# Activations for the gathered-row products kept in two PSUM banks, six row buffers, and a reordered head

## The chip, the cores and the metric

The kernel runs on one core of a Trainium2 chip. The metric is the device time of one launch in microseconds; lower is better.

## The reference, cut to what matters

Two token streams pass two trunk layers: a prompt of 128 tokens and a sample of 256 tokens, which also reads cached context. All arrays are float32, the model width is 1024. One layer is:

```
h = rmsnorm(x) * (1 + scale) + shift            # scale, shift, gate from a modulation matmul of c
z = h @ w_in        # columns: conv 768 | mla 416 | retention q,k,v,g 1024 | pool 256
mix = concat(gated conv, latent attention, retention, pooling) @ w_out
x = x + gate1 * mix
h = rmsnorm(x) * (1 + scale2) + shift2
q = h @ w_q;  s = q . subkeys                   # 8 heads, two halves, 128 keys each
eidx, gates = top 16 of the 16 x 16 best pairs, per head   # 128 experts of 16384 for each token
a = einsum('td,tkd->tk', h, u_tab[eidx])        # 128 u rows of 1024 floats for each token
y = einsum('tk,tkd->td', gates * gelu(a), v_tab[eidx])     # and 128 v rows
x = x + gate2 * y
```

After layer two a last rmsnorm gives y_prompt and y_sample; the latent cache and the retention state of the prompt are outputs too.

## The kernel before, in words

A tile is 128 tokens, one to a partition. There are six passes of the expert stage, t = 0 to 5: the prompt tile and the two sample tiles in layer one (0, 1, 2), and the same in layer two (3, 4, 5). A pass has 128 picks, and for each pick GpSimd (POOL) issues two indirect DMAs: one brings the u row of each token (128 rows of 4 KB, 512 KB) into one of five u buffers, the other brings the v row into one of five v buffers (`SLOTS`, `fetch_u`, `fetch_v`, lines 2085 to 2111). POOL's program is only this: `u(n)`, `v(n-4)`, `u(n+1)`, `v(n-3)` and so on, 1536 fetches, in front of each the wait for the buffer of five picks before to be free.

The picks are worked off in 192 groups of four. VectorE (DVE) multiplies each u row with the token's activations h2 and sums (L2029: both inputs lie in SBUF, the product is written over the u row and thrown away); ScalarE (ACT) takes the gelu of the four sums (L1507); DVE multiplies with the gates (L2034); ACT builds a diagonal matrix per row (L1518) and TensorE (PE) adds diag x v row into the two banks `ysum` (L1133). Some v rows, 222 of 768, are added by DVE instead (L2022); `shares` and `VECTOR_SHARE` choose them from estimated loads.

All other work is put between the groups. `schedule()` writes one order of stages for all engines, and each stage is cut into beats (`beats`), each with a weight and with the PSUM banks it fills. `along(t, ...)` deals the beats into the gaps between the groups of pass t so that the highest estimated load of a gap is as low as can be. So the engines each run one program in this same order: gap, group, gap, group, with PE's matmuls for group i-1 at the place of group i. `plan()` hands out the PSUM banks of the beats in turn from a ring of six; a matmul waits until the bank's last tenant is read out. `ysum` takes the other two banks.

The head is what comes ahead of the first group: modulation rows and columns (`modrow`, `modcol`), the first norm (`ln`), the input projection (`project`, stage "in"), the four mixers, `out`, the second norm, the query (`q`, L1099) and the scores, and `topk`, whose first half (`picked_ready`, L1962) lets POOL start. The second norm's beat three transposes hT back to token rows (L835) and copies them into `h2` (L1267). The projection computes conv and retention q, k by feature (L856: out is features x tokens, one matmul chain per 128 features) and the other columns by token (L849). ACT copies each out of PSUM.

Weights come as 2 MB blocks in the order of `BLOCKS` into a ring of two (`weight`, L725): block n waits until the last matmul on block n-2. SyncE (SP) issues them in program order together with the small constants (L737 to L743), which now stand behind block 4.

## Time and profile before

| what | value |
|---|---|
| median of the 3 timed runs | 2802.88 us (2790.49 to 2806.47) |
| time of the profiled execution | 2779.58 us |
| its span, first to last instruction | 2777.6 us |
| mean granted TensorE clock | 0.861 |
| busy share of PE, DVE, ACT, POOL | 68%, 63%, 19%, 62% |
| bytes moved by DMA, mean rate | 939.93 MB, 338 GB/s |
| of it by POOL's gathers | 805.40 MB, 77.6% of the DMA engines' time |
| first gather issued at | 215.06 us |

Busy is the time that instructions run. An engine can be at its limit well below 100%, where each instruction is followed by issue time in which it does nothing. Views used below: the page (busy shares and the chain of work that ended last), busy time in stretches, groups of instructions, the list of instructions in order of time, and waits. DMA share is the mean busy share of the core's 16 DMA engines; it can exceed 1 a little, since packets overlap.

### The profile page before, as it was taken

How to read it: one execution, taken by the hardware profiler on the slowest of the kernel's cores; microseconds unless marked ns; L12 is line 12 of the kernel's file. 1: busy time of each engine (PE TensorE's matmuls, PEld its weight loads, DVE VectorE, ACT ScalarE, POOL GpSimd, SP SyncE). 2: the span in 40 equal slices, each digit the busy share in tenths (PEclk: the TensorE clock that was granted, in tenths of full speed). 3: DMA queues.
4: the chain of work that ended last, by engine and by line, in shares of the span. 5: the costliest groups of instructions: out<-in, count | busy, mean ns of one | idle time of the engine just before them, and what ended most of it. 6: DMA issues, size and time to landing. Idle time of an engine off the chain costs nothing.

```text
span 2777.6 us, 20118 instructions
## 1 busy us (share of the span) xinstructions
PE 1896.3 (68%) x5650; PEld 920.6 (33%) x5650; DVE 1754.8 (63%) x3801; ACT 532.0 (19%) x1330; POOL 1722.2 (62%) x1540
## 2 busy tenths in 40 slices
PE   6868877676667554686767676767666776565665
PEld 4446444432222222263342253435222222222222
DVE  1236757675787645546779546876767776555555
ACT  3221331211121101212122113212112111111111
POOL 0004656666677655656767745776777777777775
PEclk9989988888989866797889788888989999889888
DMA  8737968999899999899999898898999999999997
GB/s 295 272 127 271 384 238 296 352 360 393 324 331 354 384 399 375 304 350 367 356 388 359 326 353 326 301 392 314 350 340 352 357 354 373 335 373 366 375 373 298
DMA packets 299877, 939.93 MB, mean 338 GB/s; under 512 B 34132, under 2 KB 48632, under 8 KB 299768
## 3 DMA queue, kind: packets, MB, share of 16 engines
q0 software_dynamic: 221184, 805.40, 77.6%
q1 hardware_dynamic: 76520, 131.25, 13.1%
q10 hardware_dynamic: 2064, 2.00, 0.2%
q8 instruction: 47, 0.77, 0.1%
q14 instruction: 62, 0.51, 0.1%
HBM read 936.55 MB, written 2.00 MB: 338 GB/s over the span
## 4 chain that ended last, share of the span: by engine, by line
POOL 29%; DMA 23%; PE 19%; issue 13%; DVE 10%; ACT 2%; SPq 2%; another core or an unknown queue 1%; ACTq 0%; DVEq 0%; POOLq 0%
POOL vbuf L2087 16%; POOL ubuf L2087 14%; DMA vbuf<-in_peer_v_dram,eidx 9%; PE ysum L1133 8%; DMA ubuf<-in_peer_u_dram,eidx 7%; DMA wring<-in_w_mod_dram 3%; DMA wring<-in_w_in_dram 3%; DVE ubuf L2029 3%; DVE acc L2022 2%; PE bank L856 2%; PE bank L849 2%; PE bank L790 2%; SPq L742 1%; PE bank L1099 1%
## 5 line engine op out<-in xcount | busy, mean ns | idle before, releaser
L1133 PE MATMUL ysum<-vbuf,diag 128*128 128x512 f32 x2184 | 1203.6, 690 | 506.8 <-DMA vbuf<-in_peer_v_dram,eidx 379.6
L2029 DVE CUSTOM_DVE_ANT_0 ubuf<-ubuf,h 128x1024 f32<-128x1024 f32 x768 | 920.4, 1225 | 517.1 <-DMA ubuf<-in_peer_u_dram,eidx 469.2
L2087 POOL DMA_INDIRECT ubuf<-in_peer_u_dram,eidx x768 | 836.5, 1089 | 626.2 <-issue 223.5
L2087 POOL DMA_INDIRECT vbuf<-in_peer_v_dram,eidx x768 | 885.5, 1153 | 412.0 <-issue 200.7
L1133 PEld LDWEIGHTS ysum<-vbuf,diag 128*128 128x128 f32 x2184 | 438.1, 217 | 1224.4 <-DMA vbuf<-in_peer_v_dram,eidx 716.6
L2022 DVE SCALAR_TENSOR_TENSOR acc<-vbuf,coef,acc 128x1024 f32<-128x1024 f32 x216 | 277.2, 1283 | 70.0 <-DMA vbuf<-in_peer_v_dram,eidx 57.0
L1507 ACT ACTIVATE act_dot<-dot 128x4 f32<-128x4 f32 x192 | 39.5, 205 | 1343.6 <-DVE dot L2029 1010.2
L1518 ACT ACTIVATE diag<-ident,coef 128x128 f32<-128x128 f32 x546 | 186.8, 393 | 312.2 <-DVE coef L2034 207.5
L856 PE MATMUL bank<-hT,wring 128*128 128x128 f32 (+1 forms) x640 | 117.5, 347 | 36.5 <-DMA wring<-in_w_in_dram 36.5
L849 PE MATMUL bank<-wring,hT 128*128 128x256 f32 (+2 forms) x320 | 113.3, 511 | 18.9 <-ACTq L1262 18.9
L856 PEld LDWEIGHTS bank<-hT,wring 128*128 128x128 f32 x640 | 105.1, 206 | 52.3 <-DMA wring<-in_w_in_dram 39.3
L790 PE MATMUL bank<-wring,cond 128*32 128x512 f32 x384 | 72.6, 896 | 61.6 <-DMA wring<-in_w_mod_dram 54.8
L1099 PE MATMUL bank<-hT,wring 128*128 128x128 f32 (+1 forms) x512 | 88.3, 334 | 0.0
L849 PEld LDWEIGHTS bank<-wring,hT 128*128 128x128 f32 x320 | 63.8, 201 | 65.6 <-issue 42.3
L1084 PE MATMUL bank<-wring,hT 128*128 128x512 f32 x192 | 85.5, 599 | 0.0
L1099 PEld LDWEIGHTS bank<-hT,wring 128*128 128x128 f32 x512 | 80.1, 198 | 9.5 <-issue 2.9
L2034 DVE TENSOR_TENSOR coef<-act_dot,gates 128x4 f32<-128x4 f32 x192 | 30.5, 159 | 64.5 <-ACT act_dot L1507 60.7
L1608 DVE TENSOR_TENSOR modc<-bank,cols 128x8 f32<-128x8 f32 x24 | 4.0, 167 | 105.8 <-PE bank L801 100.5
L2029 DVE DVE_READ_ACCUMULATOR2_ANT dot<- 128x1 f32 x768 | 62.5, 81 | 0.0
L1901 DVE MAX8 scratch<-scratch 128x8 f32<-128x128 f32 (+1 forms) x144 | 36.6, 324 | 38.0 <-ACTq L1483 34.8
L1507 ACT ACT_TABLE_LOAD x40 | 51.3, 1283 | 18.5 <-DVE dot L2029 12.6
L1084 PEld LDWEIGHTS bank<-wring,hT 128*128 128x128 f32 x192 | 37.5, 196 | 48.1 <-issue 48.1
(189 smaller groups left out, 1244.1 us busy)
## 6 DMA issues: line engine op xcount, KB each, us to landing
wring<-in_w_mod_dram SPq DMA_DIRECT2D x24, 2048.0 KB
wring<-in_w_in_dram SPq DMA_DIRECT2D x12, 2048.0 KB
wring<-in_w_out_dram SPq DMA_DIRECT2D x8, 2048.0 KB
wring<-in_peer_w_q_dram SPq DMA_DIRECT2D x8, 2048.0 KB
ubuf<-in_peer_u_dram,eidx POOLq DMA_INDIRECT x768
vbuf<-in_peer_v_dram,eidx POOLq DMA_INDIRECT x768
wring<-in_w_in_dram SPq DMA_DIRECT2D x8, 1024.0 KB
wring<-in_w_in_dram SPq DMA_DIRECT2D x4, 1664.0 KB
```

The costliest lines, as they stand in the source:

```text
L790: mm = pe.matmul(ps[g:g + 32, :], cond[:, 2 * k:2 * k + 32], w[:, k, :], start=(k < 4), stop=(k >= 4))
L849: mm = pe.matmul(ps[:, 0:n], hT[:, k, cc], w[:, k, c0:c0 + n], start=(k == 0), stop=(k == DC - 1))
L856: mm = pe.matmul(ps[:, 0:T], w[:, k, c0:c0 + P], hT[:, k, span(PROJ[m])], start=(k == 0), stop=(k == DC - 1))
L1084: mm = pe.matmul(ps[:, :], yT[:, k, cc], w[:, k, :], start=(k == 0), stop=(k == DC - 1))
L1099: mm = pe.matmul(ps[:, 0:T], w[:, k, P * i:P * i + P], hT[:, k, span(TILES[m])], start=(k == 0), stop=(k == DC - 1))
L1133: mm = pe.matmul(ysum[:, b, :], diag[:, (n - 1) % DIAGS, :], vbuf[:, pick % SLOTS, 512 * b:512 * b + 512], start=first and r == rows[0], s ...
L1507: act.activation(act_dot[:, :], dot[:, :], ACT.Gelu_apprx_tanh).then_inc(gelu_done, 1)
L1518: act.activation(diag[:, (n - 1) % DIAGS, :], ident[:, :], ACT.Copy, scale=coef[:, i % 2, r:r + 1]).then_inc(diag_built, 1)
L1901: each(lambda k: dve.max(vals[k][:, 0:8], src[k]))
L2022: dve.scalar_tensor_tensor(out=acc[:, :], in0=vbuf[:, n % SLOTS, :], scalar=coef[:, i % 2, r:r + 1], in1=acc[:, :], op0=ALU.mult, op1=ALU. ...
L2029: dve.tensor_tensor_reduce(ubuf[:, n % SLOTS, :], ubuf[:, n % SLOTS, :], h2[:, XBUF[t], :], 1.0, 0.0, ALU.mult, ALU.add, dot[:, r:r + 1]). ...
L2087: pool.indirect_dma_start(buf[:, n % SLOTS, :], None, rows, bass.IndirectOffsetOnAxis(eidx[:, t % 2, p:p + 1], 0))\
```

## The change

- `h2_bank`: two of the six ring banks become the home of the current pass's activations. At the start of each pass ACT copies h2 into them (two copies of 512 columns, behind the waits for the last tenants and, from pass 1 on, for the last u product of the pass before), and DVE's u products read them there instead of in SBUF. From the first group on the ring of the other work has four banks.
- Six u and six v buffers in place of five. Their SBUF comes from `mrow`, which moves into v buffer 0 or hT, and from `inn`, which shares `qpT`.
- The projection computes all columns by token, 512 wide; conv and retention q, k are copied to SBUF by ACT (`by_token`), transposed by PE and copied again. Its beats' weights change, and with them the dealing of passes 2 and 3. DVE no longer copies rk.
- Head: blocks 5 and 6 are issued ahead of the small constants; `logs`, `rms`, `keys` and `decay` are dealt behind the fourth and later beats of the first projection; the transposes and copies that make h2 of tile 0 come behind query and scores.

```diff
-SLOTS = G + 1
+U_SLOTS = G + 2
+V_SLOTS = G + 2
 NG = PICKS // G
 DIAGS = 4
 
 TAIL = 2
 IN_HEAD = 6
+IN_FIRST = 3
+FIRST_BLOCKS = 7
...
+def projection(m):
+
+    ts = PROJ[m]
+    got = [("zm", t) for t in ts] + [("wide", m, "conv", t) for t in ts]
+    for old, new in (("conv", "mixed"), ("mixed", "qk")):
+        for t in ts:
+            got += [("turn", m, old, t), ("wide", m, new, t)]
+    for t in ts:
+        got += [("turn", m, "qk", t), ("rvg", t)]
+    return got
+
+
+PARTS = ["conv", "mixed", "qk"]
+TURNED = {"conv": 4, "mixed": 2, "qk": 4}
+
+
+def staged(m, part, t):
+
+    return (PARTS.index(part) * len(PROJ[m]) + PROJ[m].index(t)) % 4
...
-        got = [(6, [("zm", t)]) for t in ts] + [(1.7 * nt, [("a", m, f)]) for f in range(6)]
-        got += [(3.4, [("zp", t)]) for t in ts] + [(1.7 * nt, [("rqk", m, f)]) for f in range(4)]
-        got += [(3.4, [("rk", m)])] if STREAM[m] == 0 else []
-        return got + [(7, [("rvg", t)]) for t in ts]
+        return [(1.7 if key[0] == "turn" else 5.2, [key]) for key in projection(m)]
...
-    order += [beat for _, beat in beats_of([("logs",), ("rms", 1), ("rms", 2)])]
-    order += side_by_side([("in", 0)], [("decay", 0), ("keys", 0)])
+    project_0 = [beat for _, beat in beats_of([("in", 0)])]
+    side = [beat for _, beat in beats_of([("logs",), ("rms", 1), ("rms", 2), ("keys", 0), ("decay", 0)])]
+    order += project_0[:IN_FIRST]
+    for k, beat in enumerate(project_0[IN_FIRST:]):
+        n = len(project_0) - IN_FIRST
+        order += [beat] + side[len(side) * k // n:len(side) * (k + 1) // n]
     order += side_by_side(mixers(0), mod_stages(0, range(4, 10)) + [("modscale", 0, 2)])
-    order += [beat for _, beat in beats_of([("out", 0), ("ln", 2, 0), ("q", 0), ("score", 0)])]
+    ln_2 = [beat for _, beat in beats_of([("ln", 2, 0)])]
+    order += [beat for _, beat in beats_of([("out", 0)])] + ln_2[:2]
+    order += [beat for _, beat in beats_of([("q", 0), ("score", 0)])] + ln_2[2:]
...
-    ring = 6
+    ring, taken = 6, 2
     order = schedule()
-    bank, blocks, value, total = {}, [], {}, {}
-    n = 0
+    bank, place, blocks, value, total = {}, {}, [], {}, {}
+    uses, at, size = [0] * ring, 0, ring
     for what, i, *_ in order:
         if what == "groups":
+            if size == ring:
+                size, at = ring - taken, 0
             continue
         for key in beats(what)[i][1]:
-            bank[key] = (n % ring, n // ring)
-            n += 1
+            bank[key] = (at, uses[at])
+            place[key] = len(place)
+            uses[at] += 1
+            at = (at + 1) % size
...
-        mrow = sb("mrow", [P, 2, 512])
...
+        by_token = shared.rearrange("p (n c) -> p n c", n=4)
...
-        inn = sb("inn", [P, 2, 2, DEC])
+        inn = shared[:, 0:4 * DEC].rearrange("p (h i n) -> p h i n", h=2, i=2)
...
-        ubuf = sb("ubuf", [P, SLOTS, D])
-        vbuf = sb("vbuf", [P, SLOTS, D])
+        ubuf = sb("ubuf", [P, U_SLOTS, D])
+        vbuf = sb("vbuf", [P, V_SLOTS, D])
...
-        psum = [ctx.enter_context(nc.psum_tensor(f"bank{i}", [P, 512], F32)) for i in range(RING)]
+        psum = [ctx.enter_context(nc.psum_tensor(f"bank{i}", [P, 512], F32)) for i in range(RING - TAKEN)]
+        h2_bank = ctx.enter_context(nc.psum_tensor("h2_bank", [P, TAKEN, 512], F32))
+        psum += [h2_bank[:, i, :] for i in range(TAKEN)]
...
+        def mrow(l, j):
+
+            home = vbuf[:, 0, :] if l == 0 and j < 10 else hT[:, 0:4, :].rearrange("p f n -> p (f n)")
+            return home[:, 512 * (j % 2):512 * (j % 2) + 512]
...
-            for n in range(WSLOTS, 5):
+            for n in range(WSLOTS, FIRST_BLOCKS):
...
+                for key in projection(m):
+                    kind, t = key[0], key[-1]
+                    if kind == "zm":
+                        tokens(key, t, weights("w_in", l, ("zm", last)), LAT)
+                    elif kind == "rvg":
+                        tokens(key, t, weights("w_in", l, ("rvg", last)), 512)
+                    elif kind == "wide":
+                        tokens(key, t, weights("w_in", l, ("wide", m, key[2], last)), 512)
+                    else:
+                        part = key[2]
+                        pe.wait_ge(staged_ready, nth("staged", (m, part, t)))
+                        pe.wait_ge(bank_free[slot(*key)], use(*key))
+                        ps = psum[slot(*key)]
+                        for k in range(TURNED[part]):
+                            mm = pe.transpose(ps[:, P * k:P * k + P], by_token[:, staged(m, part, t), P * k:P * k + P], ident[:, :])
+                        mm.then_inc(bank_filled[slot(*key)], 1)
...
+                    elif kind == "wide":
+                        part = key[2]
+                        n = P * TURNED[part]
+                        if part == "mixed":
+                            act.activation(zp[:, i, :], ps[:, n:512], ACT.Copy)
+                        if part == "qk" and STREAM[M_OF[t]] == 0:
+                            act.activation(rk[:, :], ps[:, GROUP_W:512], ACT.Copy)
+                        act.activation(by_token[:, staged(m, part, t), 0:n], ps[:, 0:n], ACT.Copy).then_inc(bank_free[slot(*key)], 1)
+                        act.wait_ge(bank_free[slot(*key)], use(*key) + 1)
+                        act.sem_inc(staged_ready, 1)
...
+                        dst = {"conv": za[:, 0:4, span([t])], "mixed": za[:, 4:6, span([t])], "qk": rqk[:, :, span([t])]}[part]
+                        n = TURNED[part]
+                        act.activation(dst, ps[:, 0:P * n].rearrange("p (k n) -> p k n", k=n), ACT.Copy).then_inc(bank_free[slot(*key)], 1)
...
+                if STREAM[m] == 0:
+                    act.wait_ge(state_stored, 16 * (LAYER[m] + 1))
...
+                if lo == 0:
+                    for b in range(TAKEN):
+                        act.wait_ge(h2_ready, nth("h2", (t, b)))
+                        act.wait_ge(bank_free[RING - TAKEN + b], USES[RING - TAKEN + b] + 1)
+                    if t:
+                        act.wait_ge(u_free, PICKS * t)
+                    for b in range(TAKEN):
+                        act.activation(h2_bank[:, b, :], h2[:, XBUF[t], 512 * b:512 * b + 512], ACT.Copy).then_inc(h2_placed, 1)
...
-                        dve.tensor_tensor_reduce(ubuf[:, n % SLOTS, :], ubuf[:, n % SLOTS, :], h2[:, XBUF[t], :], 1.0, 0.0, ALU.mult, ALU.add,
+                        dve.wait_ge(u_landed[n % U_SLOTS], 16 * (n // U_SLOTS + 1))
+                        dve.tensor_tensor_reduce(ubuf[:, n % U_SLOTS, :], ubuf[:, n % U_SLOTS, :], h2_bank[:, :, :].rearrange("p b n -> p (b n)"), 1.0, 0.0, ALU.mult, ALU.add,
...
-                    for b in range(2):
-                        dve.wait_ge(h2_ready, nth("h2", (t, b)))
+                    dve.wait_ge(h2_placed, TAKEN * (t + 1))
...
-                if n >= SLOTS:
-                    pool.wait_ge(u_free, n - SLOTS + 1)
-                fetch(u_rows, ubuf, u_landed, n)
+                if n >= U_SLOTS:
+                    pool.wait_ge(u_free, n - U_SLOTS + 1)
+                fetch(u_rows, ubuf, u_landed, U_SLOTS, n)
 
             def fetch_v(n):
-                held = n - SLOTS
+                held = n - V_SLOTS
                 if held >= 0 and on_vector(held):
                     pool.wait_ge(v_added, vector_rows(held))
                 elif held >= 0:
                     pool.wait_ge(v_free, tensor_rows(held))
-                fetch(v_rows, vbuf, v_landed, n)
+                fetch(v_rows, vbuf, v_landed, V_SLOTS, n)
```

## Rows read from the trace of the kernel before

**Rows 1.** The page: busy time, and the chain that ended last

```profile
PE 1896.3 (68%) x5650; PEld 920.6 (33%) x5650; DVE 1754.8 (63%) x3801; ACT 532.0 (19%) x1330; POOL 1722.2 (62%) x1540
...
POOL 29%; DMA 23%; PE 19%; issue 13%; DVE 10%; ACT 2%; SPq 2%; another core or an unknown queue 1%; ACTq 0%; DVEq 0%; POOLq 0%
```

**Rows 2.** Stretches: busy us of PE, PEld, DVE, ACT, POOL; clock, DMA share, GB/s

```profile
215.00:2778.00 2563.00, 1746.59 (x4822) 823.55 (x4820) 1693.98 (x3592) 469.10 (x1189) 1722.03 (x1536) 0.86 0.93 348
280.00:300.00 20.00, 20.00 (x72) 13.38 (x71) 15.84 (x34) 5.57 (x11) 14.57 (x15) 1.00 1.03 407
300.00:400.00 100.00, 68.88 (x214) 35.40 (x214) 64.92 (x127) 38.07 (x82) 49.89 (x44) 0.83 0.78 287
960.00:1060.00 100.00, 52.23 (x216) 20.72 (x216) 46.65 (x71) 7.70 (x18) 46.40 (x41) 0.64 1.03 399
2300.00:2700.00 400.00, 252.96 (x460) 93.93 (x460) 226.94 (x364) 44.12 (x141) 298.57 (x278) 0.86 0.97 366
```

**Rows 3.** Groups by form, POOL: busy us, mean ns; idle before and its releasers

```profile
L2087 POOL DMA_INDIRECT vbuf<-in_peer_v_dram,eidx x768 | 885.5, 1153 | 412.0 <-issue 200.7 <-PE ysum L1133 165.0 <-DVE acc L2022 32.7
L2087 POOL DMA_INDIRECT ubuf<-in_peer_u_dram,eidx x768 | 836.5, 1089 | 626.2 <-issue 223.5 <-DVE eidx L1962 214.6 <-DVE dot L2029 188.1
```

**Rows 4.** Instructions in order of time, 2407 to 2415 us (start, duration)

```profile
2407.91 1.28 DVE L1984 TENSOR_TENSOR acc<-acc,bank 128x512 f32<-128x512 f32 x2
...
2408.47 0.93 POOL L2087 DMA_INDIRECT ubuf<-in_peer_u_dram,eidx  x1 [0.31 <-issue]
...
2412.86 1.22 DVE L2029 CUSTOM_DVE_ANT_0 ubuf<-ubuf,h 128x1024 f32<-128x1024 f32 x1
2412.90 1.99 POOL L2087 DMA_INDIRECT vbuf<-in_peer_v_dram,eidx  x1 [0.30 <-issue]
```

**Rows 5.** Groups by form, DVE

```profile
L2029 DVE CUSTOM_DVE_ANT_0 ubuf<-ubuf,h 128x1024 f32<-128x1024 f32 x768 | 920.4, 1225 | 517.1 <-DMA ubuf<-in_peer_u_dram,eidx 469.2 <-issue 21.2 <-remote 11.1
L2022 DVE SCALAR_TENSOR_TENSOR acc<-vbuf,coef,acc 128x1024 f32<-128x1024 f32 x216 | 277.2, 1283 | 70.0 <-DMA vbuf<-in_peer_v_dram,eidx 57.0 <-issue 0.9 <-DVE acc L2022 0.5
...
L1978 DVE TENSOR_TENSOR acc<-ysum,acc 128x512 f32<-128x512 f32 x12 | 7.7, 686 | 1.2 <-PE ysum L1133 1.1
```

**Rows 6.** Waits of POOL: total us, times, longest us

```profile
POOL ubuf L2087 <- DVE dot L2029: 188.1, 44, 10.0
...
POOL vbuf L2087 <- PE ysum L1133: 165.0, 90, 14.9
...
POOL vbuf L2087 <- DVE acc L2022: 32.7, 16, 3.7
```

**Rows 7.** Groups by form, PE: the two ways of projecting

```profile
L856 PE MATMUL bank<-hT,wring 128*128 128x256 f32 x320 | 75.6, 397 | 19.2 <-DMA wring<-in_w_in_dram 19.2
...
L849 PE MATMUL bank<-wring,hT 128*128 128x512 f32 x96 | 43.5, 607 | 0.0
```

**Rows 8.** Instructions in order of time in the head

```profile
28.66 0.58 SPq L737 DMA_DIRECT2D iota<-shape_iota_dram  x1
...
42.67 0.60 SPq L743 DMA_DIRECT2D scratch<-in_peer_subkeys_dram  x1
...
72.68 7.41 PE L856 MATMUL bank<-hT,wring 128*128 128x128 f32 x64 [1.10 <-DMA wring<-in_w_in_dram]
...
166.25 1.97 PE L835 MATMUL bank<-ident,hT 128*128 128x128 f32 x8 [2.80 <-ACTq L1262]
...
215.06 1.07 POOL L2087 DMA_INDIRECT ubuf<-in_peer_u_dram,eidx  x1 [214.61 <-DVE eidx L1962]
```

**Rows 9.** Instructions in order of time round the first group

```profile
219.53 1.22 DVE L2029 CUSTOM_DVE_ANT_0 ubuf<-ubuf,h 128x1024 f32<-128x1024 f32 x1 [4.16 <-DMA ubuf<-in_peer_u_dram,eidx]
...
237.79 1.28 ACT L1507 ACT_TABLE_LOAD   x1
...
245.57 8.82 PE L856 MATMUL bank<-hT,wring 128*128 128x256 f32 x32 [8.28 <-DMA wring<-in_w_in_dram]
```

**Rows 10.** Groups by form, ACT: a copy of 512 columns out of PSUM

```profile
L1267 ACT ACTIVATE h<-bank 128x512 f32<-128x512 f32 x12 | 7.1, 596 | 7.7 <-PE bank L835 5.0 <-issue 2.5
```

More of the change, by code:

```diff
@@ L246, in announced @@
             yield ("rvg", t)
+        yield from (("staged", key[1:]) for key in projection(m) if key[0] == "wide")
     elif kind == "mla":
@@ L435, in plan @@
                 value[name, key] = total[name]
-    blocks.sort(key=lambda b: bank[b[3]][1] * ring + bank[b[3]][0])
-    return ring, order, bank, blocks, value
+    blocks.sort(key=lambda b: place[b[3]])
+    return ring, taken, uses, order, bank, blocks, value
 def hybrid_step(nc, a, c, outs):
     y_prompt, y_sample, new_ckv, new_krope, new_state = outs
-    RING, ORDER, BANK, BLOCKS, VALUE = plan()
+    RING, TAKEN, USES, ORDER, BANK, BLOCKS, VALUE = plan()
     WSLOTS = 2
@@ L848, in by_token @@
                     for k in range(DC):
-                        mm = pe.matmul(ps[:, 0:n], hT[:, k, cc], w[:, k, c0:c0 + n], start=(k == 0), stop=(k == DC - 1))
-                    mm.then_inc(bank_filled[slot(*key)], 1)
-                def by_feature(key, w, c0):
-                    pe.wait_ge(bank_free[slot(*key)], use(*key))
-                    ps = psum[slot(*key)]
-                    for k in range(DC):
-                        mm = pe.matmul(ps[:, 0:T], w[:, k, c0:c0 + P], hT[:, k, span(PROJ[m])], start=(k == 0), stop=(k == DC - 1))
+                        mm = pe.matmul(ps[:, 0:n], hT[:, k, span([t])], w[:, k, 0:n], start=(k == 0), stop=(k == DC - 1))
                     mm.then_inc(bank_filled[slot(*key)], 1)
@@ L1669, in project @@
             def project(m):
-                for _ in range(6 + 2 * len(PROJ[m]) + 4):
-                    yield
-                if STREAM[m] == 0:
-                    dve.wait_ge(bank_filled[slot("rk", m)], use("rk", m))
-                    ps = psum[slot("rk", m)]
-                    dve.tensor_copy(rk[:, :], ps[:, 0:GROUP_W]).then_inc(bank_free[slot("rk", m)], 1)
-                    dve.wait_ge(bank_free[slot("rk", m)], use("rk", m) + 1)
-                    yield
-                for t in PROJ[m]:
+                for _ in projection(m):
                     yield
```

130 lines of the change are left out of this document (41 added, 89 removed).

## The prediction, made before the change was run

> **What bounds the kernel now.** I read the page first. No engine is full: the highest busy share is PE's 68%. But the chain of work that ended last runs through POOL for 29% and DMA for 23%, more than PE's 19% and DVE's 10%, though POOL is busy only 62% [rows 1]. So the gathers are the place to look. The stretches view gives the stage of the groups alone: from 215 us on, 2563 us with POOL busy 1722 us for 1536 fetches, DMA share 0.93, 348 GB/s, which is 892 MB [rows 2]. The instructions in order of time show that a fetch that is not blocked takes 0.93 to 0.94 us, and that 0.30 us of issue stand ahead of each [rows 4]. POOL's own time is then 1722 + 1536 x 0.305 = 2190 us of 2563. The rest, about 373 us, is waiting for a free buffer, which the waits view splits: 188 us for DVE's u products, 165 us for PE, 33 us for DVE's additions [rows 6]. POOL, which issues both rows of each pick, is the nearest thing to a bound, and DMA is close behind: 366 GB/s at share 0.97 where only groups run, 399 to 407 GB/s where the queues are full at 1.03 [rows 2].
>
> The groups by form show what is wrong at POOL: the mean fetch takes 1.153 us for v and 1.089 us for u [rows 3], not 0.94. Time order shows when. At 2408.47 DVE multiplies acc with a PSUM bank and the fetch takes 0.93 us; at 2412.90 DVE runs u products, both inputs in SBUF, and the fetch takes 1.99 us [rows 4]. Something in a product of two SBUF tensors holds POOL back.
>
> **The change part by part.** The profiled execution took 2779.6 us (span 2777.6, so 2 us lie around it); the median of the runs is 2802.9, 23.3 us more. The sum is made against 2779.6.
>
> *h2 in PSUM.* POOL's excess is 768 x (1.153 - 0.94) + 768 x (1.089 - 0.94) = 164 + 114 = 278 us. L2029 is 920 us of DVE's two-SBUF-input work, L2022 is 277 us and stays as it is; with some 90 us of smaller kinds (an estimate) L2029 has 920/1287 = 71%, so 200 us go. Bounds: 0, if the hold does not come from the second SBUF input, and 278. I take 200, since the row of the product with one PSUM input shows none of it [rows 4, 5]. The product itself: acc<-ysum,acc takes 686 ns for 512 columns, 2 x 686 is over the 1225 ns that 1024 columns take now only by a second fixed part, so I take no change; bounds 0 and (2 x 686 - 1225) x 768 = 113 us of DVE, which is busy 66% in the stage [rows 2, 5].
>
> *What is left of the 200.* A faster POOL helps only where POOL was the last to arrive. In the stretch 2300:2700 its excess is 298.6 - 278 x 0.94 = 37 us, of it 71% or 27 us, and DMA at 399 in place of 366 GB/s has room for 33 us: kept. At 960:1060 DMA already moves 399 GB/s: nothing is kept. At 300:400 POOL is busy 50 us of 100 and waits for other engines at a DMA share of 0.78 [rows 2]: mostly nothing is kept. I take 60 of the 200 us as lost so, which leaves -140. Bounds of what is lost: 0 and 150.
>
> *Six buffers.* POOL waited 188 + 165 + 33 = 386 us in 150 waits, 2.6 us each [rows 6]. One more buffer of each kind puts POOL a pick ahead, 2 x 1.245 = 2.5 us. That could end nearly every short wait, but the long ones (10.0 and 14.9 us) come from engines that are late for a whole group, and then POOL only waits later. I take -50; bounds 0 and -150.
>
> *The copies at the start of a pass.* 2 x 0.596 us on ACT [rows 10], six times, 7 us. ACT does them behind the diagonals of the last group. Meanwhile DVE still waits to add the last v row, which POOL issues only after four u fetches of the next pass, 8 x 1.245 = 10 us, and that covers them. Without the cover: 1.5 us each, 8 us in all. Queued behind the waiting copies are the first gelu and diagonals of the pass. The first pass is different: ACT reaches the copies behind the first six projection beats. Now DVE starts at 219.5 while ACT gets to gelu at 237.8 [rows 9]; after the change the u products wait for ACT too, and beat six is a 512-wide chain that waits for the third weight block, which now lands at 245.6 but then with fewer gathers in its way. I expect the first group at 247 to 254 in place of 239. But the projection ends where it did, and it holds the next five groups, so I charge +5; bounds 0 and +15.
>
> *Head.* The transposes L835, 1.97 us, leave the path to topk. Blocks 5 and 6 come sooner, but block 6 waits for the end of "zm" near 48, and SP's other issues, 14.6 us long (28.66 to 43.3), now stand behind it and ahead of block 7. So q, k still start near 72, as in the row at 72.68 [rows 8]. Decay now sits behind the projection, so ACT's square root for the mixers comes some 4 us later. I take +2; bounds -6 and +10.
>
> *Projection.* 256 columns cost 75.6/320 = 0.236 us a matmul, 512 cost 43.5/96 = 0.453 [rows 7]: the same per column. Added are 60 transposes and 18 hand-overs PE, ACT, PE of about 1 us: I charge +8 of PE's time in the gaps, bounds 0 and +26. DVE's copies of rk go, under 1 us.
>
> *Four banks.* 298 bank uses lie behind the first group. PE now finds a bank free only when the use of four before has been read out; a read is 0.6 us [rows 10]. With four banks in turn mostly nobody waits. I take +10; bounds 0 and 298 x 0.6 = 180.
>
> Sum: -140 - 50 + 5 + 2 + 8 + 10 = -165. 2779.6 - 165 = 2614.6, and with the 23.3 us between the profiled run and the median **2638 us**.
>
> **The rivals.** (A) The hold is not from the second SBUF input. The fetch stays at 1.12 us, and -50 + 25 = -25 gives 2778. Against it: the pair 0.93 and 1.99 in rows 4. For it: a pair of rows shows when, not why; the product also writes 1024 columns to SBUF.
>
> The Trainium skill (page "SBUF — State Buffer", section "Who interferes with whom") says that a DVE instruction with two SBUF inputs disturbs only GpSimd instructions that read SBUF, and infers that generating descriptors needs the write side, so that tensor_tensor does not hold it. By that rule this is rival A and h2 in PSUM brings nothing; the trace with its 1.99 us speaks against the inference, or the indirect form reads SBUF as well, which the same rule allows.
>
> (B) Consumers are next. PE busy for 68% of the stage at a clock of 0.86 and DVE at 66% [rows 2] are late in most gaps, and 140 of the 200 us become waits: -165 + 80 = -85 gives 2718. For it: 386 us of POOL's waits are already for them.
>
> (C) Four banks decide, the slower side. PE runs one program in order; if each of the 298 uses waits for its read-out and hand-over, 0.9 us, PE's row matmuls come 268 us later, v buffers come free later and POOL waits for them: -140 - 50 + 268 + 15 = +93 gives 2896. It decides from 175/298 = 0.6 us a use. Against it: PE idles for a third of the stage.
>
> (D) DMA full throughout: 892 MB at 399 GB/s take 2236 us, -327, or 2476. Half way to it, -245, is 2558.
>
> **How the numbers follow.** Forecast 0.52, A 0.12, B 0.22, C 0.06, D 0.08. The range goes from D's half way to just short of A, with a little for each: 2555 to 2765. Under 0.5% (14 us, what a measurement of this kernel can tell from no change) stands only a thin part of A and between B and C: 0.05. Slower is C: 0.06. Faster 0.89.
>
> **What would show it.** Right: the mean fetch falls from 1.12 to about 0.99 us (200 us over 1536 fetches), is 0.94 under L2029 and long only under L2022; the stage's rate rises from 348 to 370 GB/s; POOL's waits for u shrink, those for PE shrink less. Fetches that stay at 1.1 us show A. Fetches of 0.97 with POOL's waits above 500 us show B. New waits of PE in L849 or L926 for ACT's or DVE's read-outs show C. A first gelu after 260 us shows the head's term too small. The prediction is wrong if u products take over 1.3 us from PSUM.

## The result, and the profile after

The changed kernel takes **2763.95 us** (median of 10 runs, 2755.93 to 2767.59), the kernel before 2797.1 beside it (10 runs, 2777.0 to 2806.47): a ratio of 0.9887, interval 0.9862 to 0.9913. By the ratio it is 32 us faster, where 165 were forecast; the time lies at the upper end of the range. The profiled span is 2756.8 us.

The page of the changed kernel: busy time of each engine, and the chain of work that ended last, by engine.

```profile
PE 1894.5 (69%) x5222; PEld 876.3 (32%) x5222; DVE 1744.9 (63%) x3801; ACT 539.7 (20%) x1336; POOL 1531.8 (56%) x1540
...
DVE 25%; issue 23%; PE 18%; DMA 13%; POOL 11%; another core or an unknown queue 4%; ACT 3%; SPq 2%; DVEq 0%; ACTq 0%; POOLq 0%
```

POOL fell from 29% of the chain [rows 1] to 11%; DVE rose from 10% to 25%. The stage of the groups, and the stretch 2300:2700 (busy us of PE, PEld, DVE, ACT, POOL, then clock, DMA share, GB/s):

```profile
227.00:2757.00 2530.00, 1742.91 (x4529) 792.28 (x4528) 1685.33 (x3597) 476.70 (x1198) 1531.55 (x1536) 0.85 0.94 352
2300.00:2700.00 400.00, 257.19 (x458) 95.76 (x457) 227.20 (x365) 47.09 (x146) 278.13 (x282) 0.85 0.98 374
```

Against [rows 2]: POOL is busy 190 us less (1531.55 for 1722.03), and the stage is 33 us shorter. POOL's groups by form and DVE's products, and then POOL's waits (total us, times, longest):

```profile
L2102 POOL DMA_INDIRECT vbuf<-in_peer_v_dram,eidx x768 | 776.6, 1011 | 468.6 <-issue 211.5 <-PE ysum L1154 193.3 <-remote 43.1
L2102 POOL DMA_INDIRECT ubuf<-in_peer_u_dram,eidx x768 | 755.0, 983 | 738.9 <-DVE dot L2045 299.2 <-DVE eidx L1978 227.6 <-issue 211.8
...
L2045 DVE CUSTOM_DVE_ANT_0 ubuf<-ubuf,h_bank 128x1024 f32<-128x1024 f32 x768 | 907.2, 1219 | 370.5 <-DMA ubuf<-in_peer_u_dram,eidx 266.3 <-issue 34.7 <-ACT h_bank L1543 31.7
```

The waits:

```profile
POOL ubuf L2102 <- DVE dot L2045: 299.2, 104, 23.8
...
POOL vbuf L2102 <- PE ysum L1154: 193.3, 66, 15.8
POOL vbuf L2102 <- remote: 43.1, 21, 4.6
POOL vbuf L2102 <- DVE acc L2038: 20.7, 14, 2.9
```

The mean fetch fell from 1.153 and 1.089 us [rows 3] to 1.011 and 0.983. Over 0.94 us each that leaves 1531.6 - 1536 x 0.94 = 88 us of the excess of 278: 190 us are gone, 200 were forecast. But POOL's waits were 188 + 165 + 33 = 386 us [rows 6] and are 299 + 193 + 43 + 21 = 556. Of the 190 us taken from POOL's busy time, 170 stand there again as waiting. The instructions in order of time show that the hold itself is gone (start, duration):

```profile
2408.90 1.22 DVE L2045 CUSTOM_DVE_ANT_0 ubuf<-ubuf,h_bank 128x1024 f32<-128x1024 f32 x1
2408.95 0.94 POOL L2102 DMA_INDIRECT vbuf<-in_peer_v_dram,eidx  x1 [0.30 <-issue]
...
2410.04 1.22 DVE L2045 CUSTOM_DVE_ANT_0 ubuf<-ubuf,h_bank 128x1024 f32<-128x1024 f32 x1
2410.19 0.94 POOL L2102 DMA_INDIRECT ubuf<-in_peer_u_dram,eidx  x1 [0.30 <-issue]
```

In [rows 4] one fetch beside products took 1.99 us; here two in a row take 0.94 under products with one PSUM input. The run h2_in_sbuf below, which puts only this operand back, shows that this operand is the cause. The head:

```profile
228.06 1.08 POOL L2102 DMA_INDIRECT ubuf<-in_peer_u_dram,eidx  x1 [227.61 <-DVE eidx L1978]
...
258.87 1.12 ACT L1543 ACTIVATE h_bank<-h 128x512 f32<-128x512 f32 x2 [0.35 <-ACT qpT L1314]
...
260.00 1.28 ACT L1523 ACT_TABLE_LOAD   x1
260.12 1.22 DVE L2045 CUSTOM_DVE_ANT_0 ubuf<-ubuf,h_bank 128x1024 f32<-128x1024 f32 x1 [31.74 <-ACT h_bank L1543]
```

The first gather comes 13 us later than before (215.06, [rows 8]), and the first product 40 us later (219.53, [rows 9]): DVE is idle for 31.74 us before it, and that ends with ACT's copies, which stand behind the first projection beats.

### The profile page after: what moved, and what is told of

It reads as the page before. It is cut to its first block, busy times and chain, and to the rows that moved or that the text cites. A ratio compares the mean times of both kernels' runs of the same rounds, so it can differ in the third digit from the quotient of the medians.

```text
span 2756.8 us, 19297 instructions
## 1 busy us (share of the span) xinstructions
PE 1894.5 (69%) x5222; PEld 876.3 (32%) x5222; DVE 1744.9 (63%) x3801; ACT 539.7 (20%) x1336; POOL 1531.8 (56%) x1540
## 4 chain that ended last, share of the span: by engine, by line
DVE 25%; issue 23%; PE 18%; DMA 13%; POOL 11%; another core or an unknown queue 4%; ACT 3%; SPq 2%; DVEq 0%; ACTq 0%; POOLq 0%
DVE ubuf L2045 11%; POOL ubuf L2102 6%; POOL vbuf L2102 6%; PE ysum L1154 5%; DMA vbuf<-in_peer_v_dram,eidx 4%; DMA wring<-in_w_mod_dram 3%; DMA ubuf<-in_peer_u_dram,eidx 3%; DMA wring<-in_w_in_dram 2%; DVE acc L2038 2%; PE bank L886 2%; PE bank L829 2%; PE bank L1120 2%; DVE scratch L1921 1%; DVE scratch L1919 1%
## 5 line engine op out<-in xcount | busy, mean ns | idle before, releaser
L1154 PE MATMUL ysum<-vbuf,diag 128*128 128x512 f32 x2176 | 1185.8, 691 | 463.4 <-DMA vbuf<-in_peer_v_dram,eidx 182.9
L2102 POOL DMA_INDIRECT ubuf<-in_peer_u_dram,eidx x768 | 755.0, 983 | 738.9 <-DVE dot L2045 299.2
L2045 DVE CUSTOM_DVE_ANT_0 ubuf<-ubuf,h_bank 128x1024 f32<-128x1024 f32 x768 | 907.2, 1219 | 370.5 <-DMA ubuf<-in_peer_u_dram,eidx 266.3
L2102 POOL DMA_INDIRECT vbuf<-in_peer_v_dram,eidx x768 | 776.6, 1011 | 468.6 <-issue 211.5
L886 PE MATMUL bank<-wring,hT 128*128 128x512 f32 (+1 forms) x416 | 187.0, 606 | 19.1 <-issue 8.2
L886 PEld LDWEIGHTS bank<-wring,hT 128*128 128x128 f32 x416 | 82.6, 200 | 118.9 <-issue 106.5
L1120 PE MATMUL bank<-hT,wring 128*128 128x256 f32 (+1 forms) x464 | 82.7, 339 | 0.0
L1120 PEld LDWEIGHTS bank<-hT,wring 128*128 128x128 f32 x464 | 74.6, 198 | 9.4 <-issue 2.9
L1105 PEld LDWEIGHTS bank<-wring,hT 128*128 128x128 f32 x192 | 37.3, 195 | 47.6 <-issue 47.6
L1925 DVE FIND_INDEX8 scratch<-scratch 128x8 uint32<-128x128 f32 (+1 forms) x144 | 44.9, 330 | 8.2 <-issue 8.2
L886 PE MATMUL h_bank<-wring,hT 128*128 128x416 f32 (+1 forms) x64 | 32.4, 670 | 25.0 <-ACTq L1283 14.6
```

The source lines that it names most:

```text
L886: mm = pe.matmul(ps[:, 0:n], hT[:, k, span([t])], w[:, k, 0:n], start=(k == 0), stop=(k == DC - 1))
L1105: mm = pe.matmul(ps[:, :], yT[:, k, cc], w[:, k, :], start=(k == 0), stop=(k == DC - 1))
L1120: mm = pe.matmul(ps[:, 0:T], w[:, k, P * i:P * i + P], hT[:, k, span(TILES[m])], start=(k == 0), stop=(k == DC - 1))
L1154: mm = pe.matmul(ysum[:, b, :], diag[:, (n - 1) % DIAGS, :], vbuf[:, pick % V_SLOTS, 512 * b:512 * b + 512], start=first and r == rows[0], ...
L1925: each(lambda k: dve.max_index(idx[k][:, 8:16], vals[k][:, 8:16], src[k]))
L2045: dve.tensor_tensor_reduce(ubuf[:, n % U_SLOTS, :], ubuf[:, n % U_SLOTS, :], h2_bank[:, :, :].rearrange("p b n -> p (b n)"), 1.0, 0.0, ALU ...
```

## The experiments

Six tiles pass through the gathers, 128 picks each. The table gives, for twelve of the profiled runs, the time from the first u fetch of a pass to that of the next (worked out from the start times of the fetches; the last pass ends with the span). Passes 0 to 3 run beside the next tiles' other stages, passes 4 and 5 nearly alone. One profile stands behind each line, and a profiled run can lie up to 18 us off its kernel's median (before: 2779.58 for 2797.1; five_in_sbuf: 2819.38 for 2837.51), so differences of 10 to 20 us between two lines need the last column beside them: measured time over that of the kernel before, from runs side by side. The kernels named light, short and half leave out work or data, and only tell where time goes.

```
kernel               passes 0-3   4+5    ratio
before                 1789.8    772.9   1
before_four_banks      1793.5    768.1   0.9995
before_h2_psum         1790.3    763.0   0.9891   four banks, PSUM
before_six_buffers     1756.0    776.9   0.9789
before_six_psum        1756.2    759.5   0.9769   four banks, PSUM, six
five_in_sbuf           1816.8    774.8   1.016    new order
five_buffers           1800.9    763.3   1.0006   new order, PSUM
h2_in_sbuf             1756.6    762.4   0.9862   new order, six
after                  1775.2    753.6   0.9887   new order, PSUM, six
light_consumers        1700.0    756.6   0.9632
short_rows             1688.6    759.4   0.96
light_short            1605.6    752.0   0.9267
```

### The parts of the change, undone and alone

**h2_in_sbuf**: the changed kernel, products read h2 in SBUF again (the copies stay).

```diff
-dve.tensor_tensor_reduce(..., h2_bank[:, :, :].rearrange(...), 1.0, 0.0, ...)
+dve.tensor_tensor_reduce(..., h2[:, XBUF[t], :], 1.0, 0.0, ...)
```

> The changed kernel, but the u products read h2 in SBUF again; copies, four banks, six buffers, projection and head stay. Theory 1 (the gathers were slowed by the second SBUF input, but the freed 190 us of POOL time turned into waits, since DVE, PE and ACT set the pace of most groups): mean fetch back to about 1.12 us, time 15 to 35 us above the changed kernel (2764), that is about 2790. Theory 2 (the gain of the PSUM operand is large, and the four banks or the head ate it): 100 to 150 us above, about 2890.

2756.35 us, 0.9862 (0.9809 to 0.9915): not to be told from the changed kernel, where even theory 1 expected 15 to 35 us more. The hold is back: 1.164 and 1.101 us a fetch, and POOL's waits for others are 326 us in place of 556. So in the new order, with six buffers, the whole gain of the faster fetch is lost.

**five_buffers**: the changed kernel with five of each.

```diff
-U_SLOTS = G + 2
-V_SLOTS = G + 2
+U_SLOTS = G + 1
+V_SLOTS = G + 1
```

> The changed kernel with five u and five v buffers. Theory 1 (consumers set the pace): a sixth buffer only holds a row that waits longer, so 0 to +10 us against 2764. Theory of the prediction (a buffer is worth 50 us): +50.

2797.86 us, 1.0006 (0.9983 to 1.0028): 34 us above the changed kernel, between the two expectations (up to 10, and 50). Without the sixth buffers all else in the change comes to nothing.

**before_four_banks** and **before_h2_psum**: the kernel before with the new ring of banks, then also with h2 in PSUM.

```diff
+            if size == ring:
+                size, at = ring - 2, 0
...
+act.activation(h2_bank[:, b, :], h2[:, XBUF[t], 512 * b:512 * b + 512], ACT.Copy)
```

> The kernel before, but with a ring of four banks in place of six from the first group on; nothing else. Theory 1: 0 to +8 us against 2797. Theory 2 (four banks ate the gain): +40 us or more, with new waits of PE for read-outs.

> The kernel before with h2 in PSUM and a ring of four; five buffers, old projection, old head. Theory 1: gain of 20 to 35 us over before_four_banks, so about 2770, POOL's mean fetch 1.00 us and its waits up by 130 us or more. Theory 2: its difference to before_four_banks is over 100 us.

2790.91 us, 0.9995 (0.9968 to 1.0023): four banks cost nothing. 2770.72 us, 0.9891 (0.984 to 0.9942): with five buffers and the old order PSUM is worth about 20 us beside four banks (29 by the ratios), nowhere near 140. Theory 1 held in both, within the noise.

**before_six_buffers**: the kernel before with six of each, and the edits that make room for them.

```diff
-SLOTS = G + 1
+SLOTS = G + 2
...
-        mrow = sb("mrow", [P, 2, 512])
-        inn = sb("inn", [P, 2, 2, DEC])
+        inn = shared[:, 0:4 * DEC].rearrange("p (h i n) -> p h i n", h=2, i=2)
```

> The kernel before with six u and six v buffers (mrow in a v buffer or hT, inn in qpT) and nothing else: six banks, h2 in SBUF, old projection, old head. Theory G (the gathers themselves run at a rate of their own, and what a pass loses to it is gaps of issue, which a buffer shortens): 25 to 45 us below the kernel before, as five_buffers is 34 above the changed one; about 2765, the best so far or near it. If the buffer is only worth something beside h2 in PSUM: under 10 us.

2741.43 us, 0.9789 (0.9764 to 0.9814). This part alone brings 59 us (25 to 45 were expected) and beats the whole change.

**five_in_sbuf**: the changed kernel with both undone; what is left of it is the new order, the ring and the copies.

> The changed kernel with five buffers and the u products reading h2 in SBUF: the fourth corner beside five_buffers (2798), h2_in_sbuf (2756) and the changed kernel (2764). If PSUM is worth 20 us with five buffers, as before_h2_psum against before_four_banks says: 2815 to 2820. If it is worth nothing in the new order either: 2795 to 2800.

2837.51 us, 1.016 (1.0124 to 1.0195): slower than the kernel before. Together with the three above it gives a square in the new order: with h2 in SBUF the sixth buffers are worth 2837.5 - 2756.4 = 81 us, with PSUM 2797.9 - 2764.0 = 34; PSUM is worth 40 us with five buffers (20 were expected) and nothing with six. The two stand in for one another. The old order agrees: 20 to 29 us with five buffers, 5 with six (below).

**before_six_psum**: the kernel before with six buffers, four banks and PSUM, but the old projection and head.

> The kernel before with six buffers, four banks and h2 in PSUM, but with the old projection and the old head. With five buffers and the old order h2 in PSUM was worth 25 us, with six in the new order nothing. Substitutes (what PSUM gives POOL, a sixth buffer gives too): as before_six_buffers, 2735 to 2750. Additive: 2741 - 25 = 2716 or less. Either way the distance to the changed kernel's 2764 is what the new projection and the new head cost: I expect 15 to 30 us.

2736.51 us, 0.9769 (0.9742 to 0.9796): the fastest of all, though its interval overlaps that of before_six_buffers. Against the changed kernel's 0.9887 it shows that the new projection and head cost 0.0118 x 2797 = 33 us. Of the 22 us between the two spans (2734.7, 2756.8) 9 lie ahead of the first gather (218.97, 228.06), 19 in passes 0 to 3, and -6 in the last two. POOL's waits in the passes 4 and 5 (from 1975 us), for before_six_buffers:

```profile
POOL ubuf L2093 <- DVE dot L2035: 22.4, 8, 5.8
POOL vbuf L2093 <- remote: 10.2, 4, 3.9
POOL vbuf L2093 <- PE ysum L1137: 8.3, 18, 2.5
```

and for before_six_psum:

```profile
POOL vbuf L2108 <- remote: 55.4, 18, 5.5
POOL ubuf L2108 <- DVE dot L2051: 25.2, 23, 7.4
POOL vbuf L2108 <- PE ysum L1145: 24.2, 19, 3.6
```

**old_head**: the changed kernel with the old order ahead of the first groups.

```diff
-    order += project_0[:IN_FIRST]
-    for k, beat in enumerate(project_0[IN_FIRST:]): ...
+    order += side_by_side([("in", 0)], [("decay", 0), ("keys", 0)])
```

> The changed kernel with the head's order of before: small constants behind block 4, logs and rms ahead of the projection, decay and keys beside it, h2 of tile 0 ahead of the query. If the new order costs the 13 us that the first gather comes later (228 in place of 215 us): 13 us below the changed kernel, about 2750. If the wide projection costs them, 0 to 3 us.

2765.04 us, 0.9869 (0.9841 to 0.9897). The first gather comes at 217.46 in place of 228.06, and the time is the same, the second expectation: passes 0 to 3 take 1783.6 us for 1775.2. This kernel differs from before_six_psum (0.9769) by the new projection alone, with the dealing of beats that comes of its weights. So the projection costs 0.0100 x 2797 = 28 us of the 33, and the new head nothing that can be told.

**early_place**: the changed kernel; ACT copies the first h2 as soon as it is there, ahead of the projection, and the ring shrinks to four banks there.

```diff
                         act.sem_inc(h2_ready, 1)
+                    if t == 0:
+                        place_h2(0)
```

> The changed kernel, but the ring shrinks to four banks and ACT places tile 0's activations right behind h2, ahead of the projection of tiles 1 and 2, so that the first u products don't wait for ACT (they started 13 us later against the first gather than before). If that start is lost for good: 10 to 15 us below the changed kernel, about 2752. If it is made up in pass 0, as the groups' times say (26 us late at the first group, 4 at the last): 0 to -5 us.

2778.2 us, 0.9908 (0.988 to 0.9935). The first product comes at 233.14 in place of 260.12, but the first coefficient at 271.3 for 265.0: ACT's gelu, which stands behind the same projection beats, is late anyway. The time is no better: 6 us worse by the ratios, with intervals that overlap.

### What POOL waits for once nothing holds it

**half_dve**, **half_pe** and **light_consumers** are the changed kernel with less work behind each row: products over 512 columns; diagonal matmuls over 256 of each 512; products, additions and diagonal matmuls over 64.

```diff
-dve.tensor_tensor_reduce(ubuf[:, n % U_SLOTS, :], ubuf[:, n % U_SLOTS, :], h2_bank[:, :, :]...
+dve.tensor_tensor_reduce(ubuf[:, n % U_SLOTS, 0:64], ubuf[:, n % U_SLOTS, 0:64], h2_bank[:, 0, 0:64]...
...
-mm = pe.matmul(ysum[:, b, :], diag[...], vbuf[:, pick % V_SLOTS, 512 * b:512 * b + 512],
+mm = pe.matmul(ysum[:, b, 0:w], diag[...], vbuf[:, pick % V_SLOTS, 512 * b:512 * b + w],
```

> The changed kernel with u products over 512 of 1024 columns (the rest is left out), all gathers whole: DVE gives back some 0.53 us a pick, 410 us in all. If DVE sets the pace of the groups: 100 us or more below 2764. If DMA does: under 30 us.

> The changed kernel with the diagonal matmuls over 256 of 512 columns but for the first and last row of a pass (the rest is left out): PE gives back about half of its 1186 us on rows. If PE sets the pace: 100 us or more below 2764. If DMA does: under 30 us.

> The changed kernel with every gather whole, but u products, additions and diagonal matmuls over 64 columns (the rest is left out, but for the first and last row of a pass on PE): no engine has work on the rows to speak of. Theory G: passes 4 and 5, 367 and 387 us, stay within 5%, since the gathers alone take that. If consumers set the pace: they fall to 335 us and below, which is 128 x 2 x 1.245 = 319 us of POOL plus the ends. Passes 0 to 3 show what the chores cost beside gathers: 400 us or more each.

2722.68 us (0.9713, 0.9672 to 0.9753), 2744.49 (0.979, 0.9744 to 0.9836) and 2695.41 (0.9632, 0.9589 to 0.9675). half_dve and half_pe stay well short of the 100 us expected from an engine that sets the pace. light_consumers gains 75 us in passes 0 to 3 and nothing in the last two; the passes of groups alone keep their pace with next to no work behind a row. (PE's mean granted clock was 0.616 in it, for 0.844, but the 512-wide side matmuls took 627 ns for 618, so that distorts little.)

**short_rows** fetches 1 KB of each row in place of 4 KB.

```diff
-pool.indirect_dma_start(buf[:, n % slots, :], None, rows, ...
+pool.indirect_dma_start(buf[:, n % slots, 0:256], None, rows, ...
```

> The changed kernel with gathers of 1 KB rows in place of 4 KB (the tables seen as rows of 256 columns, the rest of each buffer holds zeros or old values, other rows are read): all compute whole, a quarter of the bytes. Theory G: passes 4 and 5 fall to 320 to 340 us, POOL's own issue pace, and passes 0 to 3 by 30 us or more each. If the consumers set the pace: under 5% less anywhere.

2686.24 us, 0.96 (0.9564 to 0.9635): again in passes 0 to 3, 87 us, and again not in the last two. It was expected the other way: passes 4 and 5 at 320 to 340 us, and 30 us from each of the others, which gave 10, 42, 18 and 16 instead. Half of the gain, 45 us, lies in one stretch, from the first fetch of pick 208 to that of 256 (922 to 1123 us in the changed kernel, 915 to 1072 here). Layer two's modulation weights come there, over the same DMA engines, at a DMA share of 1.02. The changed kernel's waits in that stretch:

```profile
PE bank L829 <- DMA wring<-in_w_mod_dram: 50.2, 9, 8.4
...
POOL vbuf L2102 <- PE ysum L1154: 51.5, 5, 15.8
```

With short rows they are 1.8 and 9.5 us. So here the gathers held up PE's weights, and POOL waited for PE's rows behind them in the one program. **light_short** has both edits.

> The changed kernel with the products, the additions and the diagonal matmuls over 64 columns, and rows of 1 KB in place of 4 KB (three quarters of every row, and of every sum over them, are left out). If in the passes of groups alone the pace is a minimum over consumers and transfers, each of which hid the other, these two passes go from 367 + 388 us towards POOL's own 319 each. If POOL's side sets it, whatever the rows hold, they stay at 365 and 385 and the whole takes 2650 to 2680.

2593.25 us, 0.9267 (0.9227 to 0.9307). In passes 0 to 3 the two gains add up: 75 + 87 = 162, measured 170. That can be a round trip through the buffers, in which transfer, product, gelu, coefficient and row matmul come one behind another; or transfers bind in some stretches and the work behind them in others. The sum does not tell: if in every 16 picks only the larger of the two gains counted, they would still come to 153. What is shown is that no single bound holds through these passes. In passes 4 and 5 nothing moves. The stretch 2250:2550 of the changed kernel:

```profile
2250.00:2550.00 300.00, 198.22 (x374) 75.39 (x372) 186.95 (x327) 41.33 (x121) 210.96 (x212) 0.86 0.98 372
```

of light_short:

```profile
2250.00:2550.00 300.00, 89.06 (x320) 74.19 (x320) 34.31 (x269) 32.96 (x106) 202.49 (x215) 0.50 0.32 94
```

DVE is busy for 34 us in place of 187, the DMA engines move a quarter, and POOL makes 215 fetches for 212. POOL's own time fills most of these two passes, worked out from the starts and lengths of its fetches:

```
passes 4 and 5, us       fetches   issue   late-count waits   other waits
before                     566      157          16              17
after                      508      157          52              20
light_short                493      157          73              15
```

The rest of the two passes, some 15 us, comes after the last fetch. What the third column is comes below. Here POOL was last to arrive, as the prediction had it; of the 58 us that the shorter fetches gave, 36 went to it.

**light_half** is light_consumers with 64 rows to a gather.

```diff
-pool.indirect_dma_start(buf[:, n % slots, :], ..., eidx[:, t % 2, p:p + 1], 0))
+pool.indirect_dma_start(buf[0:64, n % slots, :], ..., eidx[0:64, t % 2, p:p + 1], 0))
```

> The changed kernel with the light consumers of light_consumers and each gather fetching 64 rows in place of 128, rows of 4 KB (the other 64 tokens' rows are left out). Half the descriptors. If the number of descriptors that lie outstanding in POOL's queue stops it, the stalls ahead of fetches go, and the last two passes fall well below 365 and 385. If the pace has to do with the fetch as an instruction, they stay. The fetch's own time tells whether it goes by rows: under 0.94 us if so.

2685.3 us, 0.9596 (0.956 to 0.9632); the last passes take 370.6 and 380.2 us. A fetch of 64 rows takes 0.90 us for 0.94, so its time hardly goes by rows, and neither does the pace. So the number of rows under way is not what stops POOL.

What stops POOL there is seen in light_short (lines of POOL, PE and ACT in order of time):

```profile
2334.48 1.11 PE L1156 MATMUL ysum<-vbuf,diag 128*128 128x64 f32 x4 [1.33 <-issue]
...
2337.07 1.11 PE L1156 MATMUL ysum<-vbuf,diag 128*128 128x64 f32 x4 [1.48 <-DMA vbuf<-in_peer_v_dram,eidx]
2337.98 0.95 POOL L2104 DMA_INDIRECT ubuf<-in_peer_u_dram,eidx  x1 [0.30 <-issue]
...
2338.55 0.20 ACT L1525 ACTIVATE act_dot<-dot 128x4 f32<-128x4 f32 x1 [4.17 <-issue]
...
2342.44 0.99 ACT L1536 ACTIVATE diag<-ident,coef 128x128 f32<-128x128 f32 x3 [3.69 <-remote]
2342.62 0.94 POOL L2104 DMA_INDIRECT vbuf<-in_peer_v_dram,eidx  x1 [3.69 <-remote]
```

POOL's v fetch and ACT's diagonal start 0.2 us apart, each after a wait that no engine ended by the view ("remote"). By the code, and by counting fetches and matmul rows, both wait for `v_free` to count the row of pick 678, whose matmuls ended on PE at 2328.12, 14 us before. The recorded updates of that semaphore show four within 0.2 us at 2342.36 to 2342.54, and none between 2333.96 and these, while PE did the two rows shown. So PE's count came late and in a burst. (The traces hold only some 376 to 420 of about 545 updates, and ends of matmuls are modelled; the case rests on two engines that start together, and on an update recorded beside nearly every such wait, 44 of the 47 here.) Such waits, over 1 us ahead of a v fetch whose buffer PE's row had left over 2 us before:

```
kernel               waits    us
before                 7      16
before_six_buffers     5      14
h2_in_sbuf             5      10
before_h2_psum        24      67
before_six_psum       31      81
after                 26      60
light_consumers       54     147
short_rows            33      87
light_short           47     133
light_half            58     163
ten_eight_short       17      64
twelve_short          20      61
```

The last two kernels come next.

With h2 in SBUF and its hold they are few, with POOL at its full pace many. The side work meets something like it: ACT's waits in passes 0 to 3 for which the view finds no engine ("remote") are 30 us in the kernel before, 58 in the changed one, 407 in light_short.

**twelve_short**: light_short with twelve v buffers in the same space. **ten_eight_short**: with ten, and eight diagonals.

```diff
-V_SLOTS = G + 2
-DIAGS = 4
+V_SLOTS = 10
+DIAGS = 8        # twelve_short: V_SLOTS = 12, DIAGS = 4
...
-        vbuf = sb("vbuf", [P, V_SLOTS, D])
+        vbuf = sb("vbuf", [P, V_SLOTS, D // 2])
```

> light_short (light consumers, rows of 1 KB; most of every row and of the sums over them is left out) with twelve v buffers in place of six, in the same space. In light_short POOL stands 2 to 5 us ahead of a v fetch although PE's row left that buffer 14 us before, and ACT's diagonal, which waits for the same count of v_free, starts within 0.2 us of it: PE's signals come late. By that theory twelve buffers cover the late signal: the waits of POOL for v go, and the last two passes fall from 369 and 383 us to 325 to 350. If POOL or its queue is the limit (the fetch, its instructions, its descriptors), the passes stay at 369 and 383.

> twelve_short (light consumers, rows of 1 KB; most of every row is left out) with ten v buffers and eight diagonals in place of twelve and four. In twelve_short POOL's v fetches still stop, and each time ACT's next diagonal starts within 0.3 us of them: both wait for v_free, which counts rows that PE did long before; the diagonal waits for the row of four before. If the late count stops POOL through this ring of four diagonals (diagonal, then gelu, then coefficients, then u products, then u buffers), eight free it: the last two passes fall from 376 and 386 us to 350 or less, and the whole to 2600 or less. If the stops are not PE's count, or if the count comes still later with more rows under way, they stay at 370 to 390.

2725.53 us (0.9704, 0.9668 to 0.9741) and 2694.49 (0.9646, 0.9569 to 0.9723). Both slower than light_short, and the last passes keep 376 + 386 and 373 + 388 us. My theory's number, 350 or less, was wrong both times. POOL's late-count waits are fewer, 20 and 17 for 47, but the count comes later: 28 to 33 us behind the row in most waits of twelve_short, 22 to 28 in most of ten_eight_short, under 17 in light_short. POOL looks at the count only when the buffer comes round, which is later with more buffers; but it still stands back then. In ten_eight_short:

```profile
2440.19 1.12 PE L1156 MATMUL ysum<-vbuf,diag 128*128 128x64 f32 x4 [1.26 <-DMA vbuf<-in_peer_v_dram,eidx]
2440.84 0.40 ACT L1536 ACTIVATE diag<-ident,coef 128x128 f32<-128x128 f32 x1 [4.46 <-remote]
2441.08 0.95 POOL L2105 DMA_INDIRECT vbuf<-in_peer_v_dram,eidx  x1 [1.40 <-remote]
```

The v fetch waits here for the row of pick 672, which PE had ended at 2418.9, 22 us before. With four diagonals the bursts hold at most four updates, with eight up to eight: PE's count falls behind by as many rows as the ring lets it. More buffers don't cover it. Bursts of three and more come almost only while POOL stands still (200 of 204, in ten of the traces, over 1 us after its last fetch), though single updates came late while it fetched too. What holds the count back stays open. In twelve_short POOL's waits for u products are 496 us for light_short's 207; why its passes 0 to 3 take 1728 us for 1606 stays open beyond that.

**before_five_seven**: before_six_psum with five u and seven v buffers.

> before_six_psum with five u and seven v buffers, in the same space. If late signals of PE's rows are what POOL waits for in the passes of groups alone, the seventh v buffer is worth more than the sixth u buffer: 2715 to 2735, with the last two passes below 372 and 387. If the waits are for rows that are really late, or are POOL's own, u waits grow by as much as v waits shrink: 2737 or above.

2781.7 us, 0.9899 (0.9875 to 0.9924): 45 us slower than six and six (36 by the ratios), the second expectation. POOL's waits for u products went from 271 to 424 us. The sixth u buffer is worth more than a seventh v buffer.

## Why the prediction was wrong

**What bounds the kernel.** That the gathers are the place to look was right. That POOL is "the nearest thing to a bound" was reckoned over the whole stage, by adding its busy time, hold and issue. It holds in passes 4 and 5, where fetches and issue are 723 of 756 us. In passes 0 to 3 POOL waited 356 us, transfers, consumers and weights each cost time there, and POOL's hold was mostly slack.

**h2 in PSUM, the hold.** Right in mechanism and size: 200 us forecast, 190 measured, the product's time unchanged (1219 ns for 1225). Rival A is excluded: fetches of 0.94 us stand beside products. The Trainium skill (page "SBUF — State Buffer", section "Who interferes with whom") infers that a DVE instruction with two SBUF inputs does not disturb descriptor generation; for these indirect fetches before, after and h2_in_sbuf speak against that inference. The fetch also reads its row numbers (`eidx`) from SBUF, which the same section's rule for GpSimd instructions that read SBUF would cover; no run here separates the two.

**What is left of the 200: the step that failed.** I had 60 us lost and 140 kept; alone PSUM keeps 20 to 29 (before_h2_psum beside before_four_banks), with six buffers 5 or nothing. The working had the right sight and the wrong reach. It said of 300:400 "mostly nothing is kept", but priced that as if such stretches were a small part, when passes 0 to 3 are 1790 of the 2563 us. In the old order they take 1790 us with the hold and 1790 without, and with six buffers 1756 and 1756: with six nothing is kept there. (With five the medians differ by 20 us and the two profiled runs by 9, so up to 20 us may be kept.) The kernel before showed why, in POOL's waits of its passes 0 to 3:

```profile
POOL ubuf L2087 <- DVE dot L2029: 171.8, 41, 10.0
POOL vbuf L2087 <- PE ysum L1133: 151.7, 68, 14.9
...
POOL vbuf L2087 <- DVE acc L2022: 32.7, 16, 3.7
```

356 of the 386 us of waits lie there (until 2004 us): there POOL was often early already. Between before_six_buffers and before_six_psum the excess over 0.94 fell by 210 us (1727.0 to 1517.6 busy) and POOL's waits rose from 346 to 561, 215 us. In passes 4 and 5, "DMA at 399 in place of 366 GB/s has room for 33 us: kept" was nearer: 5 to 17 us are kept there. But room on the DMA engines was not the limit: short_rows at a third of their time has the same pace. There a wait that was small before (7 times, 16 us) takes its place, PE's late count.

**Six buffers.** -50 forecast, -59 measured alone. Right. But the sum added it to PSUM's -140, and the two are not independent: on top of PSUM the sixth buffers bring 34.

**Copies, head, projection, banks.** +5, +2, +8 and +10 forecast. Head and projection together were +10 and measured about +33; the projection was the mis-sized one, +8 for about 28 (old_head beside before_six_psum). It lengthened passes 0 to 3 by 19 to 27 us; by what path is not shown. The head's 13 us had no price (old_head is equal), and four banks measured 0. The copies have no run of their own. "I expect the first group at 247 to 254" fits them: with PSUM in the old order its coefficients come at 246 and 248 (before_h2_psum, before_six_psum; 239 before). In the changed kernel they come at 265, since projection and head moved the copies too; placing them first gained nothing (early_place). So the parts add up: -59 for the buffers, about -5 for PSUM on top and +33 make -31, for 32 us measured.

**Rivals.** B, "Consumers are next", came nearest: its waits above 500 us are there (556), though the mean fetch of 0.997 us was the forecast's own sign. Its 80 us of further loss was too small, since PSUM's 140 became 0 to 40. Its mechanism is shown in part: consumers of 64 columns free 75 us, all in passes 0 to 3. That the time fell just inside the range was luck: the range was built from terms that did not come. C did not come: four banks brought 0 us for 268. D did not come: at a third of the DMA time the last two passes are no faster. In the 200 us round the modulation weights DMA did bind, by short_rows.

## What to carry to other kernels

Time taken from an engine's instruction is time won only where nothing else was late: split the span into stages first, and in each ask whether the engine waits there already. POOL's 356 us of waits in the passes with side work were the sign that its hold was slack there. Two edits can stand in for one another and then don't add; test each alone and both undone, as the best kernel here leaves part of the change out. If two suspects each leave a stage as it was, take both away together before naming a third. And gains that add over a long stretch don't prove a chain: look where in it each was made.

## What the runs showed of the hardware

An indirect fetch of 128 rows keeps POOL for 0.94 us where nothing holds it, of 64 rows for 0.90 (light_half), and rows of 1 KB or 4 KB make no difference (means of 0.998 in short_rows and 0.997 in the changed kernel). Beside DVE products with two SBUF inputs one took 1.99 us, beside products with one PSUM input 0.94.

Unexpected was the late count: the count of PE's rows reached POOL and ACT up to 33 us after the row (twelve_short), often in bursts of up to four or eight updates some 60 ns apart. It showed most when POOL fetched at full pace. Passes 4 and 5 took between 751 and 777 us in every kernel here, whatever the rows, the consumers or the buffers. By the accounting above, POOL's fetches and issue are most of that time and the late count most of the rest; no run here removes the late count to prove it.
